# Block one in three passes over the tokens instead of two

## The edit

Block one runs three times: over tile one with the meta tokens, over tile two, and over tiles three and four. Everything that carried a half now carries a part. The state of the convolution is handed on twice. The gates' products, which the first run did inside `scan`, are now done at the head of `merge` in every run. The units of tile one begin behind the first run; 128 of them are planned into the second run (`PLAN_TILE`), and 384 units are left for the third, by a new `PLAN_ONE`. In the second run VectorE alone uses the rows; TensorE takes its share in the third.

```diff
-PLAN_ONE = (128, 128, 150, 8)
-
-SETS_S, SETS_Q, SETS_F, SETS_J = 5, 8, 16, 3
-
-CHOICES = ((0, 0, 4), (0, 4, 8), (1, 0, 8))
+Part = namedtuple("Part", "first T M A")
+PARTS = (Part(0, 1, META, 0), Part(1, 1, 0, META + P), Part(2, 2, 0, META + 2 * P))
+
+
+PLAN_TILE = (32, 28, 44, 6, 18)
+PLAN_ONE = (90, 60, 128, 8)
+
+SETS_S, SETS_Q, SETS_F, SETS_J = 5, 4, 16, 3
+
+CHOICES = (((0, 0, 4), (0, 4, 8)), ((0, 0, 4), (0, 4, 8)), ((0, 0, 4), (0, 4, 8), (1, 0, 8)))
...
-        def block_one(half, buffers, lend, bg, plans):
+        def block_one(turn, buffers, lend, bg, plans, sums, u, chosen, weight, short):
+            part = PARTS[turn]
+            M, T, W = part.M, part.T, part.T * P
...
-        block_one(0, [free[:, i * 512:(i + 1) * 512] for i in range(7)], spare, None, ())
-        bg.start(0, u[0], part_h[0], chosen[0], weight[0], chosen_ready)
-        block_one(1, [uT[:, i, 0:META + TOK - SC_TAPS + 1] for i in range(7)],
-                  (part_h[1], tiles_of(u1[:])), bg, PLAN_ONE + (UNITS,))
-        bg.start(1, u1, part_h[1], chosen1, weight1, chosen_ready)
+        block_one(0, [free[:, i * 512:(i + 1) * 512] for i in range(7)], spare, None, (), False, *own[0], short)
+        bg.start(0, own[0][0], part_h[0][:, 0:1, :], *own[0][1:], chosen_ready)
+        block_one(1, [part_h[1][:, 1, i * 144:(i + 1) * 144] for i in range(7)],
+                  (part_h[1][:, 0:1, :], tiles_of(u1[:, 1:2, :], P)), bg, PLAN_TILE, False, *own[1], short)
+        bg.start(1, own[1][0], part_h[0][:, 1:2, :], *own[1][1:], chosen_ready)
+        block_one(2, [uT[:, i, 0:META + TOK - SC_TAPS + 1] for i in range(7)],
+                  (part_h[1], tiles_of(u1[:], TOK)), bg, PLAN_ONE + (4 * SLOTS,), True, u1[:], chosen1[:], weight1[:],
+                  tiles_of(u1[:], TOK))
+        bg.start(2, u1, part_h[1], chosen1, weight1, chosen_ready)
...
 # scan, TensorE
-                if q < N and gating:
-                    pe.wait_ge(gate_in[q // 4 % 2], 16 * (q // 8 + 1))
-                    if q:
-                        pe.wait_ge(gate_used, q)
-                    for k in range(KD):
-                        ins = pe.matmul(gate_bank, gate_slab[q // 4 % 2][:, k, q % 4 * P:(q % 4 + 1) * P],
-                                        uT[:, k, M:M + TOK], start=k == 0, stop=k == KD - 1)
-                    ins.then_inc(gate_done, 1)
...
 # Experts
-        self.tensor_units = [n for n in range(SLOTS, 2 * SLOTS) if n % 8 in self.IN_SCAN]
+        self.tensor_units = [n for n in range(self.BEGUN + PLAN_ONE[0], 2 * SLOTS) if n % 8 in self.IN_SCAN]
...
 # merge
-        own_gates = half == 1
-        sources = [w_in[in_slab(O_G) + s] for s in range(4)] if own_gates else []
+        sources = [w_in[in_slab(O_G) + s] for s in range(4)]
...
-            if bg:
-                pe.wait_ge(bg.complete, 1)
+            if sums:
+                pe.wait_ge(bg.complete, part.first - 1)
...
-BG_MERGE = (54, 6, 6, 6, 4, 4)
+BG_MERGE = ((10, 3, 3, 2, 2, 1), (54, 6, 6, 6, 4, 4))
```

More of the change, by code:

```diff
@@ L436, in block_one @@
                     project(frame, slab_loader, ident, uT, z, xs, xs_meta, bt, bt_meta, bf, cf, dt,
-                            conv, carry, buffers, half, bg, (small_in, 16 * SMALL_LOADS),
-                            None if half else (spare_slabs[2:4], [f[2] for f in in_first]), *choice[1:])
+                            conv, carry[turn - 1] if turn else None, carry[turn] if turn < 2 else None,
+                            buffers, part, bg, (small_in, 16 * SMALL_LOADS),
+                            None if turn else (spare_slabs[2:4], [f[2] for f in in_first]), *choice[1:])
                     end_stage()
@@ L441, in block_one @@
                     scan(frame, (ident, identb, upper, ones, hidden, eps),
-                         z, xs, xs_meta, bt, bt_meta, bf, cf, dt, state, small.head_rows, half, bg,
-                         None if half else (uT, gates, lend[6:8]))
+                         z, xs, xs_meta, bt, bt_meta, bf, cf, dt, state, small.head_rows, part, bg, sums)
                     end_stage()
-                    if half:
+                    if turn == 2:
                         second.close()
                 with ExitStack() as mixed:
-                    yT = sbuf(mixed, "yT", [P, INNER // P, TOK])
+                    yT = (choice[0][:, 0:INNER // P * W].rearrange("p (k n) -> p k n", n=W) if turn == 1
+                          else sbuf(mixed, "yT", [P, INNER // P, W])[:])
                     plan()
-                    merge(frame, ident, uT, z, yT, gates, tiles_of(u1[:]), part_h[half], small, half, bg)
+                    merge(frame, ident, uT, z, yT, gates, short, tokens, small, part, bg, sums)
                     end_stage()
-            if half == 0:
+            if turn == 0:
                 choice.append(second.enter_context(nc.sbuf_tensor("choice", [P, TT * INNER + GROUPS * TOK], F32,
@@ L455, in block_one @@
             with ExitStack() as ctx:
-                xT = uT[:, :, 0:TOK] if half else sbuf(ctx, "ffn_uT", [P, KD, TOK])
+                xT = uT[:, :, 0:W]
                 slab = lend[4:6] or [sbuf(ctx, f"q_slab{i}", [P, KD, SLAB])[:] for i in range(2)]
                 plan()
-                keys, keys_in = sbuf(ctx, "keys", [P, 2 * PH, P]), sem("keys_in", keep=True)
-                first = [(keys[:], t["peer_sub_keys"], keys_in)]
+                keys = (sbuf(ctx, "keys", [P, 2 * PH, P])[:] if turn == 2
+                        else part_h[1].rearrange("p m (a b) -> p (m a) b", b=P))
+                keys_in = sem("keys_in", keep=True)
+                first = [(keys, t["peer_sub_keys"], keys_in)]
                 first += first_slabs("q", slab, t["peer_w_q"])
-                norm_turn("ffn_", part_h[half], None, xT, 0, row_gain_dram=t["ln_ffn"], keep=u[half], bg=bg, ahead=first)
+                norm_turn("ffn_", tokens, None, xT, 0, row_gain_dram=t["ln_ffn"], keep=u, bg=bg, ahead=first)
                 end_stage()
                 plan()
-                choice.extend(route(
-                    frame, slab_loader, ident, xT, slab, chosen[half], weight[half], state if half else choice[0],
-                    small.count, bg, [f[2] for f in first[1:]], chosen_ready, keys, keys_in))
+                choice[1:] = route(
+                    frame, slab_loader, ident, xT, slab, chosen, weight, state if turn == 2 else choice[0],
+                    small.count, turn, bg, sums, [f[2] for f in first[1:]], chosen_ready, keys, keys_in)
                 end_stage()
@@ L604, with project @@
 Coming = namedtuple("Coming", "x room gain xT slab landed rest rest_in")
-def project(frame, slab_loader, ident, uT, z, xs, xs_meta, bt, bt_meta, bf, cf, dt, constants, carry,
-            buffers, half, bg, constants_in, loaded=None, choice_exp=None, choice_made=None):
+def project(frame, slab_loader, ident, uT, z, xs, xs_meta, bt, bt_meta, bf, cf, dt, constants, old_carry,
+            new_carry, buffers, part, bg, constants_in, loaded=None, choice_exp=None, choice_made=None):
     nc, t, sem, sbuf, psum, block, enter, leave, leave_sync = frame
-    M = 0 if half else META
-    W = M + TOK
-    A = META + TOK if half else 0
+    T, M, A = part.T, part.M, part.A
+    W = M + T * P
+    later = part.first > 0
     CONV = 4 * KD
@@ L637, in project @@
         TURNED = 3 * KD
-        Z_TILES = INNER // SLAB * TT
-        z_slab, conv_slab = (0, 2) if half else (CONV // 8, 0)
-        z_product, conv_product = (0, 2 * Z_TILES) if half else (CONV, 0)
+        Z_TILES = INNER // SLAB * T
+        Z_SIGNS = 4 // T
+        z_slab, conv_slab = (0, 2) if later else (CONV // 8, 0)
+        z_product, conv_product = (0, Z_SIGNS * Z_TILES) if later else (CONV, 0)
         source = lambda n: act_out[n % 3] if n < 2 * KD else bf[:, n - 2 * KD, :]
@@ L647, in _ @@
             parts = [(lambda s: w_in[in_slab(O_XS) + s], 8), (lambda s: w_in[in_slab(O_Z) + s], 4)]
-            if half:
+            if later:
                 parts.reverse()
@@ L680, in z_tiles @@
                                             start=k == 0, stop=k == KD - 1)
-                            if k == KD // 2 - 1:
+                            if (k + 1) % (KD // Z_SIGNS) == 0:
                                 ins.then_inc(product, 1)
-                        ins.then_inc(product, 1)
-            if half:
+            if later:
                 z_tiles()
@@ L690, in _ @@
                     pe.wait_ge(landed[s], 16 * (conv_slab + n // 8 + 1))
-                if n < 4 and half:
+                if n < 4 and later:
                     pe.wait_ge(z_used, Z_TILES - 3 + n)
@@ L703, in _ @@
             pe.wait_ge(turn_used, TURNED)
-            for m in range(TT + (M > 0)):
-                rows = P if m < TT else META
-                at = A + M + m * P if m < TT else 0
+            for m in range(T + (M > 0)):
+                rows = P if m < T else META
+                at = A + M + m * P if m < T else 0
                 for k in range(KD):
@@ L710, in _ @@
```

(121 more changed lines are left out.)

185 lines of the change are left out of this document (90 added, 95 removed).

## The computation

```python
u = rmsnorm(h, ln_mix)                                   # h: 16 meta tokens and 512 tokens
z, xs, bs, cs, dt, sb, sc, sx, gates = split(u @ w_in)   # 11,296 columns
y_ssd = ssd_branch(z, xs, bs, cs, dt, ...) @ w_out       # causal convolution, chunked scan with a carried state
y_sc  = (sb * causal_dwconv(sc * sx, conv_w)) @ sc_w_out
g = sigmoid(gates)
h = h + (g[:, :1024] * y_ssd + g[:, 1024:] * y_sc) @ w_o
u = rmsnorm(h, ln_ffn)
# 8 heads choose 16 of 16,384 experts each: 128 expert rows per token
eidx, g = choose(u @ w_q, sub_keys)
act = gelu(einsum('td,thkd->thk', u, expert_u[eidx]))
h = h + einsum('thk,thkd->td', g * act, expert_v[eidx])
```

## Where the time went without the edit

| | before |
|---|---|
| time, median of 3 runs (lowest to highest) | 3014.53 us (3002.95 to 3020.01) |
| profiled execution, own time | 3007.29 us |
| its span | 3005.6 us |
| TensorE matmul busy | 2381.2 us (79%) |
| VectorE busy | 1752.3 us (58%) |
| ScalarE busy | 574.6 us (19%) |
| GpSimd busy | 1218.9 us (41%) |
| moved by transfers | 832.05 MB, mean 277 GB/s |

### Profiler output for the unedited kernel

How to read it: one execution, slowest core, us unless ns; L and a number is a source line. 1 busy time by engine, 2 the same in 40 slices (tenths; PEclk the granted TensorE clock), 3 DMA queues, 4 the chain that set the end, 5 groups by cost and what they waited for, 6 DMA issues and landing times. The chain is left out here.

```text
span 3005.6 us, 28171 instructions
## 1 busy us (share of the span) xinstructions
PE 2381.2 (79%) x9768; PEld 1667.1 (55%) x9768; DVE 1752.3 (58%) x3620; ACT 574.6 (19%) x1560; POOL 1218.9 (41%) x1058
## 2 busy tenths in 40 slices
PE   7989899889747866997787943874887915999988
PEld 6847788565634544885553632342764402556765
DVE  3314410279997976477778769768676796000510
ACT  4412300112322120000112002311132000112321
POOL 0000000015887667476555856755655673000000
PEclk9998899999978987998898966887968957999989
DMA  4331134348999999799878997988998997242366
GB/s 165 125 135 57 71 140 157 120 152 354 413 362 349 363 372 405 309 417 418 345 279 312 338 386 283 357 329 353 413 359 331 413 411 276 106 163 105 148 238 244
DMA packets 173228, 832.05 MB, mean 277 GB/s; under 512 B 20880, under 2 KB 21136, under 8 KB 156192
## 3 DMA queue, kind: packets, MB, share of 16 engines
q0 software_dynamic: 147456, 536.94, 46.7%
q1 hardware_dynamic: 25632, 293.33, 24.8%
HBM read 828.09 MB, written 2.10 MB: 276 GB/s over the span
## 5 line engine op out<-in xcount | busy, mean ns | idle before, releaser
L1197 POOL DMA_INDIRECT expert_rows<-in_peer_u,chosen x512 | 664.4, 1298 | 1014.7 <-DVE chosen L1768 660.1
L1197 POOL DMA_INDIRECT expert_rows<-in_peer_v,chosen x512 | 551.1, 1076 | 275.6 <-issue 145.4
L1271 DVE SCALAR_TENSOR_TENSOR expert_rows<-expert_rows,u 128x1024 f32<-128x1024 f32 x512 | 602.6, 1221 | 62.1 <-DMA expert_rows<-in_peer_u,chosen 47.4
L2910 PE MATMUL mlp_up<-mlp_xT,mlp_slab 128*128 128x384 f32 (+1 forms) x1024 | 241.2, 395 | 110.0 <-issue 79.0
L1231 PE MATMUL expert_sum<-expert_rows,expert_diag 128*128 128x512 f32 x496 | 245.9, 643 | 30.8 <-ACT expert_diag L1218 30.0
L2910 PEld LDWEIGHTS mlp_up<-mlp_xT,mlp_slab 128*128 128x128 f32 x1024 | 161.9, 199 | 192.4 <-issue 103.4
L1281 DVE SCALAR_TENSOR_TENSOR h<-expert_rows,expert_coef,h 128x1024 f32<-128x1024 f32 x194 | 251.1, 1295 | 18.5 <-DMA expert_rows<-in_peer_v,chosen 12.5
L1281 DVE SCALAR_TENSOR_TENSOR u<-expert_rows,expert_coef,u 128x1024 f32<-128x1024 f32 x190 | 246.1, 1295 | 14.9 <-DMA expert_rows<-in_peer_v,chosen 9.1
L2901 PE MATMUL mlp_down<-mlp_slab,upT 128*128 128x512 f32 x512 | 222.2, 592 | 0.0
L1231 PEld LDWEIGHTS expert_sum<-expert_rows,expert_diag 128*128 128x128 f32 x496 | 96.5, 204 | 140.5 <-issue 140.4
L1394 PE MATMUL mix_product<-uT,mix_slab 128*128 128x258 f32 (+1 forms) x768 | 170.0, 384 | 4.7 <-DMA mix_slab<-in_w_in 4.3
(11 more groups left out here) (547 smaller groups left out, 3373.4 us busy)
## 6 DMA issues: line engine op xcount, KB each, us to landing
in_slab<-in_w_in SPq DMA_DIRECT2D x22, 2048.0 KB
expert_rows<-in_w_in SPq DMA_DIRECT2D x21, 2048.0 KB, 7.7
mix_slab<-in_w_in SPq DMA_DIRECT2D x16, 2048.0 KB, 8.8
mlp_slab<-in_w_up SPq DMA_DIRECT2D x16, 2048.0 KB, 8.2
mlp_slab<-in_w_down SPq DMA_DIRECT2D x16, 2048.0 KB, 7.6
mix_slab<-in_ssd_w_out SPq DMA_DIRECT2D x8, 2048.0 KB, 8.5
out_slab<-in_w_out SPq DMA_DIRECT2D x6, 2048.0 KB, 8.3
mix_slab<-in_sc_w_out SPq DMA_DIRECT2D x4, 2048.0 KB, 9.2
```

Source lines behind the costliest of these rows:

```text
L1197: pool.indirect_dma_start(out=self.row(n), out_offset=None, in_=self.tables[0 if dot else 1], in_offset=bass.IndirectOffsetOnAxis(ap=picks ...
L1271: dve.scalar_tensor_tensor(self.row(n), self.row(n), 1.0, u, ALU.mult, ALU.mult, accum_out=dot).then_inc(self.rows_used, 1)
L2910: ins = pe.matmul(bank[n % UPS][:, 0:W], slab[i % R][:, k, j * P:(j + 1) * P], xT[:, k, :], start=k == 0, stop=k == KD - 1)
```

## Timing with the edit

Run time went up by 3.8%.

The changed kernel took 3122.38 us, the median of 10 runs (3105.80 to 3139.19), against 3011.99 us of the kernel before in 10 runs on the same chips (2981.19 to 3026.17). The ratio is 1.038, with a 95% interval of 1.0341 to 1.0419: 110 us slower. The profiled execution of the changed kernel took 3123.92 us, with a span of 3122.0 us.

The account below looks back on a forecast made before the run. Block one's first half delays the first row; behind it VectorE is full, later the transfers. +195 us ahead of the third pass, 130 us saved there: net +65, lowered to +50, 3065 us; 8 in 10 within 2990 to 3125.

Parts of the forecast that it names:

- The first pass: Block one over tile one: about 430 us until rows can start, where GpSimd had waited 659.8 us for the first choice.
- The price of the split: Block one's two narrow passes against one wide: 25 us narrow products, 20 us gates' products, 90 us what does not halve.
- narrow products: Two narrow passes of 1,792 products, 0.120 us each at 128 columns against 0.225 at 256, cost 25 us more.
- the gates' products: Moved from the scan, where they shared steps with VectorE's work, to stand alone in the merge: estimated 20 us net.
- what does not halve: Second run of the scan's start, norms, keys, choices and stage changes in block one: estimated 90 us.
- block two would give nothing back: Block two starts with the same 512 rows done, so nothing comes back later.
- First failed step: Second pass: 128 dot products, 156 us on VectorE, about 60 us of it lengthening the scan and the search.
- Second failed step: Third pass's merge: 45 us saved, where TensorE stood half idle until the first tile's sums were complete.
- the projection: Third pass's projection: 25 us expected saved with 128 rows fewer in the pass.
- the scan: Third pass's scan: 60 us expected saved with 128 rows fewer in the pass.
- the 130 us forecast: Third pass, 128 rows fewer: 25 us from projection, 60 from scan, 45 from merge, of at most 156 us.
- overlap: Whole kernel: net +65 us taken down to +50, since overlap may hide some of the estimates.

## Review

### Why the forecast had the direction, and too little of it

**The main cause.** The change made the kernel slower because two passes over one tile take much more than one pass over two. With no expert row used in the second pass, the three-pass kernel took 3125.73 us against 3000.01 us of the kernel before on the same chip, and its two narrow passes 393 + 373 = 766 us where one wide run took 634 us: +132 us. The early rows, for which the passes were split, gave next to nothing: moving 128 of them into the second pass lengthened it by 92 us and shortened the third by 97 us, and the two kernels' times are not told apart. The 132 us hold the move of the gates' products from the scan into the merge, which was not tried alone.

**What held.** The first pass was put at 430 us; the first choice came at 413.8 us, instead of 659.8 us. The price of the split was forecast as 25 us for narrow products, 20 us for the gates' products and 90 us for what does not halve, 135 us in all, and came out at 132 us. The price of a product held: 128 columns took 0.121 us against 0.225 us at 256, as read from block two (0.120 us). The rest agrees in the sum only: TensorE's busy time grew by 49 us, 24 more than the narrower products make, and its idle time by 82 us, and no run divides these between the gates' products and what does not halve. That the sum came so close is in part luck. That block two would give nothing back held too: 1366.1 us against 1362.0 us.

**First failed step: what the rows cost the second pass, and where.** The forecast took 128 dot products of 1.22 us, 156 us of VectorE, and let 60 us of them lengthen the pass, in the scan and the search. The rows lengthened it by 92 us. Against the kernel with no row used there, the scan grew by 22 us and the stage with the search (norm and choice) by 15, where the forecast had all its 60; the projection grew by 33 us and the merge by 22, the two stages that stream most slabs, for which it had nothing. VectorE's dots were the smaller part: cut to 16 columns, 134 us less on VectorE, they gave back 21 us, 10 of them in the scan and none in the merge. The other 71 us stayed with the rows still fetched. The forecast's own rows showed the transfers full, at a share of 1.02, in all three stretches from 800 us on and not only later, yet it gave the transfers no part of the rows' cost in this pass.

What the 71 us are made of was read from the traces and not tried one by one. TensorE's idle time until a slab landed was 59 us in this pass, 34 us in the second pass of the kernel with no row used there and 24 us in the first pass, against 18 us in the wider first half before. A narrow product uses up a slab in about half the time: four slabs of gates' weights fed 59.3 us of products at 256 columns and 31.3 us at 128, so 14.8 and 7.8 us each, while such a slab took 8.6 us to land in the first pass. That slabs land later beside rows is not shown: for the four slabs of the choice's queries the median from issue to landing was 10.8 us in the second pass (14.8 us with the dots cut short), 9.8 us in the kernel with no row used there and 9.5 us in the first pass, where one pair had 13.9; for the other slabs of the second pass no time is on record. The Trainium skill, "DMA: Bandwidth & Descriptors", section "SWDGE vs HWDGE vs iDMA", says that a transfer engine takes turns between the queues that GpSimd's and SyncE's transfers feed. The longer waits beside rows agree with that, but no run here shows the turns. Besides the slab waits there are a lower granted clock (0.85 against 0.92, 24 us more busy TensorE for as many products) and VectorE's waits for rows, 29.4 us ahead of the dots cut short, which stand in its program before other work of the stage.

**Second failed step: the merge of the third pass, forecast at -45 us, measured at +5 us.** The forecast explained the stretch in which TensorE stood half idle before the change by the first tile's sums not being complete. That was a misreading of the kernel before: VectorE had added up the first tile's sums by 1105 us, 57 us ahead of the idle stretch. In the third pass they are complete about 60 us ahead of the merge, and the stretch is still there, 40 us in which TensorE finished 20 products and waited for no semaphore. It ends soon after the 54 rows at the merge's head have come in. What follows takes 206 us whether many rows fall into it or few, so that the 22 rows that this merge lost (128 planned instead of 150) saved nothing. With 36 rows at the head instead of 54, and the same 128 rows planned for the merge, the stretch lasted 15 us instead of 40, the merge fell from 311 to 286 us, and the kernel took 3088.02 us, 1.0279 times the kernel before instead of 1.038. This is the largest miss, 50 us. Why TensorE is slow in that stretch stays open.

**The other terms.** The third pass gave 43 us in the projection, where 25 us were forecast, and 68 us in the scan, where 60 us were. Before, TensorE waited 50 us between these two stages for the projection's last rows on VectorE; with 90 rows instead of 128 that wait is 7.5 us. The forecast counted 156 us of VectorE as freed; 34 sums went back from TensorE to VectorE with the new shares, so against the kernel with no row used in the second pass it was 109 us, and 61 us of TensorE. Together the third pass gave 106 us of the 130 us forecast.

**The sum.** +217 us ahead of the third pass where +195 us were forecast, -106 us where -130 us were, and +4 us in block two make the 116 us between the two spans; the medians differ by 110 us. The forecast had +65 us from its own terms and took off 15 us more for overlap that might hide some of them, a step without a row behind it; the terms came out larger together and not smaller.

### What to carry to other kernels

Cutting a pass over the tokens to start dependent work sooner costs a second run of everything that does not scale with tokens: here 82 of the 132 us that the split cost were idle time of TensorE. Before work is moved beside a stage that streams weights, ask what the stage waits for once its products are half as long; the moved work's own engine time may be the small part. And a saving of background rows counts only where rows set the stage's length: look for the stretch that shrinks with them, as the head of the merge did and its body did not.

### What the runs showed of the hardware

TensorE can lose its pace with no semaphore awaited. For 37 to 40 us it finished a product about every 2 us instead of every 0.22 us, in the kernel before and after alike, while gathers flowed without a break at a DMA share of 1.02 to 1.03 and VectorE worked off their rows; its granted clock read 0.92 to 0.97 in the 47 to 50 us ahead and 0.51 to 0.52, near the lower of its two levels (1.2 GHz of 2.4), in the slow stretch. The gaps came first: the first two products with gaps ahead of them still took 0.38 us, those behind them mostly 0.58 us or more. The pace came back 3 to 5 us after GpSimd had issued the last gather of the run, and with 18 rows fewer it came back 25 us sooner. A full DMA share alone doesn't do it: at 1400 to 1450 us of the changed kernel TensorE was busy for 49.7 of 50 us at a share of 1.01.

What holds the issue back was not tried. The Trainium skill, "Runtime: NRT & Kernel Launch", section "Instruction fetch mechanics", says that an engine's code is streamed in blocks of 16 KiB and that crossing such a block is mostly hidden. The instruction queue in this trace moves blocks of that size (91 packets, 1.49 MB), but no run here shows whether late code is what slows TensorE in that stretch.
